# Order of the first loads, of the rotary tables and of the q/k matmuls in the first projection of a hybrid decoder layer

### Which function is being tuned?

```python
h = rmsnorm(x, g_mix)                       # x: (8, 2048, 2048) f32
proj = h @ w_in                             # 5120 columns
u, c_gate, b_gate, q, k, v, q_m = split(proj)
q = apply_partial_rope(rmsnorm(q, g_q), cos, sin)   # per head half of 64
k = apply_partial_rope(rmsnorm(k, g_k), cos, sin)   # rotary on the first 16 of 64
y_conv = rmsnorm(short_gated_conv(u, c_gate, b_gate, conv_w), g_conv_out)
y_diff = diff_attention(q, k, v, lam, g_sub)        # 8 heads, two causal softmax maps each
y_mem = rmsnorm(memory_cross_attention(q_m, rmsnorm(mem) @ w_mem_kv), g_mem_out)
x = x + concat(y_conv, y_diff, y_mem) @ w_o
hf = rmsnorm(x, g_ffn)
out = x + (silu(hf @ w_gate) * (hf @ w_up)) @ w_down
```

### What does the change do?

Loads: the small constants that hold the identity and the rotary frequencies are issued first, then tile 0, positions, and only columns 0 to 579 of the other constants; the rest of them follows after tiles 1 to 4, under a buffer name of its own. Weight blocks 6 and 7 are issued before tile 1; SyncE issues tile 1 only when block 6 has landed, and GpSimd issues block 8 only when block 7 has. The rotary tables, both parts, are emitted right after the norm of tile 0, with a tiny Exp behind the Sin. In the loop over tiles the first twelve q/k matmuls of tile t-1 and the q/k transposes of tile t-2 are emitted ahead of the row transposes of tile t (for t = 1, all sixteen matmuls); what is left of tile t-1 stays behind the transposes and the row norm of tile t+2.

```diff
+        bcst2 = Buf("cst2")
...
+        P.op("sp", lambda e: e.dma_start(out=tmpc, in_=cst_d[:, NPC:NPC + 640]), writes=[btmpc], dma_key="cst1")
         xload(0)
         P.op("sp", lambda e: e.dma_start(out=posi, in_=pos_d), writes=[brope], dma_key="pos")
-        P.op("sp", lambda e: e.dma_start(out=tmpc, in_=cst_d[:, NPC:NPC + 640]), writes=[btmpc], dma_key="cst1")
-        P.op("sp", lambda e: e.dma_start(out=cst, in_=cst_d[:, 0:NPC]), writes=[bcst], dma_key="cst")
+        P.op("sp", lambda e: e.dma_start(out=cst[:, 0:580], in_=cst_d[:, 0:580]), writes=[bcst], dma_key="cst")
+        for blk, ui in ((6, 0), (7, 1)):
+            wl(blk, ui)
+        P.settle("sp", [bU[0]])
         xload(1)
-        xload(2)
-        for blk, ui in ((6, 0), (7, 1), (8, 2)):
-            wl(blk, ui)
...
         def rope_tables2():
             act(lambda e: e.activation(out=tab, in_=tab, func=AF.Sin), [brope], [brope])
+            act(lambda e: e.activation(out=lamt[:, 4:5], in_=epsb, func=AF.Exp), [beps, blam], [blam])
...
         norm_rows(xs[0], bxs[0], xb[0], bxb[0], stx[0], bstx[0])
+        P.settle("pool", [bU[1]])
+        wl(8, 2)
+        rope_tables()
+        rope_tables2()
+        norm_rows(xs[1], bxs[1], xb[1], bxb[1], stx[1], bstx[1])
+        xload(2)
         xload(3)
-        norm_rows(xs[1], bxs[1], xb[1], bxb[1], stx[1], bstx[1])
         xload(4)
-        rope_tables()
+        P.op("sp", lambda e: e.dma_start(out=cst[:, 580:NPC], in_=cst_d[:, 580:NPC]), writes=[bcst2], dma_key="cst2")
         for t in range(NT):
+            if t > 0:
+                pg = proj_tile(0, t - 1, 0, 2)
+                for _ in range(4):
+                    next(pg)
+                    tick()
             drain(trans_rows(xb[t % 2], bxb[t % 2], c_gmix, hT, slice(t * 128, (t + 1) * 128), bhT[t]))
             if t + 2 < NT:
                 norm_rows(xs[(t + 2) % 3], bxs[(t + 2) % 3], xb[t % 2], bxb[t % 2], stx[t % 2], bstx[t % 2])
                 if t + 5 < NT:
                     xload(t + 5)
-            if t == 0:
-                rope_tables2()
...
             if t > 0:
-                drain(proj_tile(0, t - 1, 0, 2))
+                drain(pg)
```

More of the change, by code:

```diff
@@ L436, in late_consts @@
         def late_consts():
-            dve(lambda e: e.tensor_scalar(out=c_gsub, in0=c_gsub, scalar1=1.0 - LAM_INIT, scalar2=None, op0=ALU.mult), [bcst], [bcst])
+            dve(lambda e: e.tensor_scalar(out=c_gsub, in0=c_gsub, scalar1=1.0 - LAM_INIT, scalar2=None, op0=ALU.mult), [bcst2], [bcst2])
             dve(lambda e: e.memset(Vm, 1.0), [], [bVm])
@@ L535, in h1 @@
             def h1():
-                dve(lambda e: e.tensor_tensor(out=tmp, in0=bank(bk), in1=gain, op=ALU.mult), [PB[bk], bcst], [btmp[si]])
+                dve(lambda e: e.tensor_tensor(out=tmp, in0=bank(bk), in1=gain, op=ALU.mult), [PB[bk], bcst, bcst2] if rope_t is None else [PB[bk], bcst], [btmp[si]])
                 give(bk)
@@ L803, in epilogue @@
                     after(5, lambda: pool(lambda e: e.tensor_tensor(out=ysb[par].rearrange("p (n c) -> p n c", n=4), in0=av.rearrange("p (n c) -> p n c", n=4),
-                                                                    in1=c_gsub.unsqueeze(1).to_broadcast([128, 4, 128]), op=ALU.mult), bavs + [bcst], [bysb[par]]))
+                                                                    in1=c_gsub.unsqueeze(1).to_broadcast([128, 4, 128]), op=ALU.mult), bavs + [bcst2], [bysb[par]]))
                     after(7, lambda: finish(h, gp, par))
@@ L1051, in m2 @@
                 for n in range(4):
-                    dve(lambda e, n=n: e.scalar_tensor_tensor(out=ybm[:, n * 512:(n + 1) * 512], in0=ym[:, n * 512:(n + 1) * 512], scalar=st5[:, 8 + n:9 + n], in1=c_gmo, op0=ALU.mult, op1=ALU.mult), [bym, bst5, bcst], [bybm])
+                    dve(lambda e, n=n: e.scalar_tensor_tensor(out=ybm[:, n * 512:(n + 1) * 512], in0=ym[:, n * 512:(n + 1) * 512], scalar=st5[:, 8 + n:9 + n], in1=c_gmo, op0=ALU.mult, op1=ALU.mult), [bym, bst5, bcst2], [bybm])
             after(2, m1)
```

### What did one profiled run look like?

One profiled execution on the slowest core, in us unless ns is written; L12 is line 12 of the kernel. 1 busy time (PEld: TensorE's weight loads), 2 busy tenths in 40 slices (PEclk: granted clock), 3 DMA queues, 4 the chain that ended last, 5 costly groups with the idle time before them and its releaser, 6 DMA issues.

```text
span 3262.7 us, 45379 instructions; the slowest of 8 cores (3240.5 to 3262.7 us)
## 1 busy us (share of the span) xinstructions
PE 3019.3 (93%) x17268; PEld 1489.8 (46%) x17268; DVE 915.8 (28%) x1737; ACT 631.3 (19%) x1031; POOL 290.9 (9%) x482
## 2 busy tenths in 40 slices
PE   4999988999777699999999999999999999999997
PEld 3545555445544344444444444444444444444443
DVE  4644454446355333300012100022100022100122
ACT  3434434344555411100000000000000000000000
POOL 3411122012100011100000000000000000000000
PEclk9999999999898799999999999999999999999999
DMA  7420210321441364331238822258622279422088
GB/s 193 107 51 5 48 33 13 56 49 46 83 82 33 79 184 149 122 67 35 36 93 226 199 39 39 39 130 226 167 39 39 39 193 227 102 39 39 12 205 213
DMA packets 116773, 308.26 MB, mean 94 GB/s; under 512 B 12624, under 2 KB 26960, under 8 KB 104016
## 3 DMA queue, kind: packets, MB, share of 16 engines
q1 hardware_dynamic: 96976, 202.59, 21.1%
q0 software_dynamic: 19584, 102.77, 18.6%
HBM read 316.84 MB, written 91.23 MB: 125 GB/s over the span
## 4 chain that ended last, share of the span: by engine, by line
PE 69%; DMA 16%; DVE 7%; issue 4%; ACT 2%; POOL 1%; SPq 1%; DVEq 0%; ACTq 0%; POOLq 0%
PE ps L1194 36%; PE ps L511 20%; DMA run<-arena 10%; PE ps L1227 5%; DMA out<-arena 3%; PE ps L752 3%; PE ps L734 2%; DMA arena<-run 1%; DVE arena L791 1%; DVE arena L793 1%; DMA arena<-x 1%; PE ps L489 1%; ACT arena L814 1%; POOL arena L803 1%; PE ps L526 1%
## 5 line engine op out<-in xcount | busy, mean ns | idle before, releaser
L1194 PE MATMUL ps<-arena 128*128 128x512 bf16 x5632 | 1223.7, 380 | 15.7 <-DVE arena L1230 15.7
L511 PE MATMUL ps<-arena 128*128 128x512 bf16 (+1 forms) x4224 | 863.7, 355 | 16.6 <-DVE arena L536 6.5
L1194 PEld LDWEIGHTS ps<-arena 128*128 128x128 bf16 x5632 | 552.5, 98 | 686.3 <-issue 27.3
L1227 PE MATMUL ps<-arena 128*128 128x512 bf16 x2816 | 615.4, 382 | 12.9 <-DVE arena L1199 11.5
L511 PEld LDWEIGHTS ps<-arena 128*128 128x128 bf16 x4224 | 396.4, 99 | 383.0 <-issue 75.2
L1227 PEld LDWEIGHTS ps<-arena 128*128 128x128 bf16 x2816 | 276.4, 98 | 351.9 <-issue 25.3
L1199 DVE TENSOR_TENSOR arena<-ps,arena 128x1024 bf16<-128x1024 f32 x88 | 107.7, 1224 | 1083.2 <-ACT arena L1198 1083.2
L1198 ACT ACTIVATE arena<-ps 128x1024 bf16<-128x1024 f32 x88 | 90.1, 1024 | 1603.8 <-PE ps L1194 1603.8
L1230 DVE TENSOR_TENSOR arena<-ps,arena 128x512 f32<-128x512 f32 x256 | 177.0, 691 | 511.3 <-DMA arena<-run 290.8
L814 ACT ACTIVATE arena<-ps 128x1024 bf16<-128x1024 f32 (+1 forms) x288 | 276.7, 971 | 102.4 <-PE ps L734 101.2
L752 PE MATMUL ps<-arena 128*128 128x129 bf16 x2176 | 181.5, 228 | 49.7 <-DVE arena L793 23.8
(11 more groups left out here) (101 smaller groups left out, 1020.9 us busy)
## 6 DMA issues: line engine op xcount, KB each, us to landing
arena<-run SPq DMA_DIRECT2D x256, 256.0 KB, 5.5
run<-arena SPq DMA_DIRECT2D x192, 256.0 KB, 5.7
arena<-wgu POOLq DMA_DIRECT2D x88, 512.0 KB, 7.1
arena<-x SPq DMA_DIRECT2D x32, 1024.0 KB, 4.9
arena<-wmix POOLq DMA_DIRECT2D x32, 1024.0 KB, 13.7
arena<-wd POOLq DMA_DIRECT2D x16, 1408.0 KB, 15.6
run<-arena SPq DMA_DIRECT2D x16, 1024.0 KB, 4.0
out<-arena SPq DMA_DIRECT2D x64, 256.0 KB, 6.2
```

The costliest lines, as they stand in the source:

```text
L511: ins = e.matmul(out, lhsT=l_, rhs=r_, start=(kc == 0), stop=(kc == nk - 1))
L1194: ins = e.matmul(bank(bo_ + hf), lhsT=w[:, kc, :], rhs=hT[:, kc, tsl], start=(kc == 0), stop=(kc == KC - 1))
L1227: ins = e.matmul(bank(bk), lhsT=actT[:, ci, rsl], rhs=wdv[:, ci, :], start=(ci == 0), stop=(ci == UC - 1))
```

### How fast was the old version?

| what | value |
|---|---|
| median of 3 runs | 3293.36 us (3255.5 to 3312.19) |
| profiled execution, own time | 3264.59 us |
| span of the slowest core (of 3240.5 to 3262.7) | 3262.7 us |
| TensorE matmul busy | 3019.3 us, 93% of the span |
| VectorE, ScalarE, GpSimd busy | 915.8, 631.3, 290.9 us |
| TensorE matmul busy in 0 to 40 us | 1.87 us |
| DMA in 0 to 60 us | 12.79 MB, 213 GB/s mean |
| GpSimd scaling of a row tile (L478) | 1998 ns mean, 34 times |
| first stage ends (first attention matmul, L734) | 157.40 us |

### What happened to the run time?

The kernel now needs 0.99% more time.

The changed kernel took 3320.93 us (median) against 3293.2 us before; the ratio is 1.0099, 95% interval 1.0056 to 1.0142, which on 3293.2 us is 33 us longer (18 to 47).

The account below looks back on a forecast made before the run. TensorE was taken to set the pace once it runs. 21 us lost in the steady tiles against 11 us won at the start gave about 10 us longer: likeliest 3295 us, range 3255 to 3330.

Parts of the forecast that it names:

- Only the first stage is touched: The change acts only on the first load and the first head pair's projection, about 157 of 3262.7 us.
- The row norm goes first on ScalarE and GpSimd: Steady tiles: the next tile's row norm precedes this tile's q/k Square, holding ScalarE 2.7 us and GpSimd 2.0 us.
- The size of the wait: 1.5 us over 14 tiles, 21 us: Before each steady tile's q/k transposes, TensorE waits near 1.9 us instead of 0.38, 21 us lost over 14 tiles.
- The clock: Matmuls slow after every tile's wait: 14 times 1.4 us plus a later restart, 3340 us; slower by over 2%: 0.04.
- The start, 11 us off: Kernel start: tile 0's q/k matmuls need 3.7 MB, near 18 us; with tile 1 and third block, near 30 us.
- The sum: Whole kernel: net about 10 us longer, a third of a per cent; chance of staying within 2% 0.94.

### Why was the prediction right, and which of its sizes were off?

The main cause: moving the q/k matmuls ahead of the next tile's row transposes put the row norm of a later tile ahead of the current tile's q/k norm on ScalarE and GpSimd, so TensorE waited 2.41 us a tile instead of 0.37. With this loop alone the first stage ended 30.5 us later and the kernel took 1.0092 times as long as before (1.0063 to 1.0122). With the whole change, but the row norm emitted behind the q/k norm, the stage ended 29 us sooner than with the whole change and the ratio to before was 1.0003 (0.9976 to 1.0031).

**Only the first stage is touched.** Right as far as the runs show. The end of that stage moved by 25.5 us (median of the cores), of the 33 us measured with an interval of 18 to 47. The 7 us left over are inside the interval; where they lie was not tested. Some of them may be cores at a lower clock: 13 of the 15 runs that the ratio counts for the changed kernel had a core with a mean clock of 0.964 or less, and the two without took 3285.1 and 3290.7 us. That is 25 and 31 us above the 3259.8 us (median) of the eleven runs of the kernel before that the later ratios count, none of which had a core under 0.972.

**The row norm goes first on ScalarE and GpSimd.** This step was right: the prediction had the q/k Square wait behind Square, Ln and Exp of the row norm, and the rotary work behind GpSimd's scaling. The trace shows both: the q/k matmuls end near 50.7 us, their Square starts at 52.70 us, 0.11 us after the row norm's Exp began, and the rotary work begins at 54.90 us, when GpSimd has finished scaling rows. The Trainium skill (TensorE: Matmul & The Clock Gate, the table of figures at its head) calls the queues of ScalarE, VectorE and GpSimd strict first in, first out; the trace agrees, as the Square's 2.0 us of delay while its input was ready shows.

**The size of the wait: 1.5 us over 14 tiles, 21 us.** Mis-sized. The wait grew from 0.37 to 2.41 us, and a tile from 6.85 to 8.89 us, 2.04 us more. The chain from the end of the q/k matmuls to their transposes was put at 6.4 us (its parts add up to 6.5) and measured 6.9: the rotary work began 4.2 us (not 4.0) after the matmuls, and what follows it on VectorE, with the handovers, took 1.1 us (not 0.9). And only 12 of the periods below have a row norm in front, since the last tiles leave none to make. From the first q/k transposes to the last lie fifteen periods: 104.3 us before, 134.8 us after. Of the 30.5 us between, 12 times 2.04 is 24.5 us. Beyond twelve equal tiles the first twelve took 3.7 us before and 8.1 us after. Of the 4.4 us between, 2.5 stand in tiles in which the TensorE clock fell and 0.7 in the two tiles around the setup of later constants on VectorE (fifth turn of the loop), where it fell in both kernels; 1.2 stand in two tiles in which GpSimd issued a weight block (0.60 us each) ahead of the rotary work while the matmuls ran at full speed, a term that the prediction did not have. The last three periods add 1.6 us.

**The clock.** It was named as the way to a real slowdown, if every wait brought it down: 14 times 1.4 us on top of 3295 us and the rest of 3340 us from a later restart, some 25 us for which no row was given. It fell behind some waits and not behind others: after the same 2.41 us wait the 16 row transposes took 1.05 us at 57.85 us and 1.85 us at 66.74 us. But much of what slow matmuls lose comes off the next wait, which after five of the six slow tiles is 0.8 to 2.1 us. In one of them TensorE was busy 8.08 us instead of 6.49, and the tile took 9.91 us instead of 8.89. So the cost stayed at 3 us or so in all (the 2.5 and 0.7 above).

**The start, 11 us off.** Too much by more than a factor of two: the first q/k transposes came 4.0 us sooner on the slowest cores, and with the new loads and tables alone the stage ended 4.5 us sooner and the kernel took 0.9986 times as long (0.9972 to 1.0000). The prediction divided bytes by a mean rate and had the third weight block on the chip near 30 us. That block let V start only at 40.34 us, because it was issued when the second block had landed, at 25.52 us, and took 14.8 us more. Nor could the first q/k matmuls run near 18 us. The second block came at 25.5 us, and the copy of tile 0's transposes stood on VectorE behind the rotary tables, which waited for the positions until 18.06 us; the matmuls began at 28.38 us. The new loads are not what brought them there: with the new loop alone, on the old loads, they began at 28.15 us.

**The sum.** Some 10 us were forecast as the net of 21 lost and 11 won; the stage shows 30.5 lost and 4.0 won on the slowest cores, 26.5 us. Both terms had the right sign, and both erred to the same side. The forecast of no change by more than 2% held because the stage is 5% of the span. That 3320.93 us lies inside 3255 to 3330 us is in part luck: the range was as wide as the scatter of the times before, and the net inside it was out by more than a factor of two.

### What carries over to other kernels?

When a piece of work is emitted earlier, look on every engine at what it now passes and what now passes it: here the TensorE order changed as meant, while ScalarE and GpSimd were handed the row norm of a later tile before the work TensorE would wait for next. Put work that is not due for a tile behind the chain that is due now; here this one move took the wait from 2.41 to 0.55 us. A load that is held back until another has landed starts its whole landing time from there, so sum issue and landing of the chain rather than bytes over a mean rate.

### What did the runs show of the hardware?

The clock of a pair of cores fell without a wait. Windows of the kernel after, in the feed-forward part, core 7 and then core 5 (columns: window, its length, busy time and instructions of TensorE, its weight loads, VectorE, ScalarE, GpSimd, then the granted clock, DMA share and GB/s):

```profile
1450.00:1500.00 50.00, 50.00 (x192) 20.66 (x190) 3.67 (x3) 3.07 (x3) 1.05 (x2) 0.81 0.14 21
```

```profile
1450.00:1500.00 50.00, 50.00 (x233) 22.68 (x232) 4.90 (x4) 4.10 (x4) 2.11 (x4) 1.00 0.24 43
```

TensorE is busy throughout on both, but core 7 issues 192 matmuls in the time in which core 5 issues 233. Core 6 shows the same 0.81 over the same stretch; cores 4 and 5 of the same die, at 0.99 to 1.00, have no such stretch. From the first gate matmul to the first down matmul cores 6 and 7 took 336.3 us and the other six 307.7, as all eight did before. The Trainium skill (TensorE: Matmul & The Clock Gate, Seeing it yourself) tells of a limiter that takes a whole die to 13/16, 81.2%, once three of its cores run dense matmuls; the level agrees with this trace, while here it held for two cores of the die and not for the other two, though all were busy. The profile of the kernel before has no such stretch; whether the change makes them likelier was not tried.

In the first stage the clock fell after waits for the q/k norm, but not after each. Windows of the kernel after, tile by tile, the same columns:

```profile
57.62:66.51 8.89, 6.49 (x52) 4.19 (x53) 4.85 (x6) 3.78 (x8) 3.39 (x5) 1.00 0.37 119
...
97.59:107.50 9.91, 8.08 (x53) 5.29 (x53) 4.85 (x6) 3.78 (x8) 3.40 (x5) 0.83 0.28 105
```

Both tiles follow a wait of 2.41 us. The first runs at 1.00, which is 2.4 GHz. The second begins at 0.50 (97.60 to 99.60 us), which is 1.2 GHz; its mean of 0.83 mixes the two levels, and it takes 9.91 us.
